# A decoder trunk on one Trainium2 core: one rotary product moved to GpSimd, and the four engines' order in the differential-attention heads rewritten

### What is the reference?

```python
q, k, v = split(x @ w_in, 3)                 # 8 heads; each has two maps of width 64, v of width 128
q = apply_rope(q, cos, sin); k = apply_rope(k, cos, sin)
for each block of 128 queries:
    s = einsum('bqhcd,bkhcd->bhcqk', q_blk, k) * 64 ** -0.5
    s = where(kpos <= qpos, s, -inf)
    p = softmax(s)
    p = p[:, :, 0] - lam * p[:, :, 1]        # the two maps of a head
    o = p @ v
o = rms_norm(o, subln_w) * (1.0 - lambda_init)
return o @ w_out
```

### What was edited?

The product `qk_raw * cos` leaves VectorE's `rope` and becomes `rope_cos` on GpSimd, which starts when `qk_raw` is written; VectorE waits for it (`rope_pool`) before it adds. GpSimd does both products of a head ahead of its v copy. `take` now waits for GpSimd's reading of `qk_raw`. Beside that, the orders of a looped head become:

- TensorE: fill 0, rotate k, fill 1 to 2, scores 0, scores 1, fill 3 to 4, turned_out, fill 5, turn 0, scores 2, values 0, fill 6 to 7, turn 1, scores 3, values 1, fill 8 to 9, turn 2, fill 10, values 2, fill 11 to 12, rotate q, turn 3, fill 13 to 14, values 3, fill 15.
- VectorE: rope k, maxima 0, maxima 1, normed (row_factor and scaled_out in one), mix 0, out_lo, split_lo, mix 1, maxima 2, maxima 3, mix 2, split_lo, mix 3, rope q.
- ScalarE: exps 0, exps 1, out_hi, split_hi, PTs 0, exps 2, PTs 1, exps 3, PTs 2, split_hi, take q, PTs 3, take k.

The last head gets the same order with its own splits, and three entries of `ATT_FILL` are earlier. The number of instructions of every other kind stays. The diff, cut to its core:

```diff
-ATT_FILL = [(1, 0, 0), (7, 0, 1), (8, 0, 2), (9, 0, 3), (10, 1, 0), ...
+ATT_FILL = [(1, 0, 0), (5, 0, 1), (6, 0, 2), (8, 0, 3), (10, 1, 0), ...
...
+            def rope_cos(g, kind):
+                wait_read(pool, kind, T_QK // 2 + g)
+                pool.wait_ge(rope_head, R_DVE0 - RD_N + RD_N * g + (RD["qr"] if kind == 0 else RD["kr"]))
+                nc.gpsimd.tensor_tensor(rope1[kind][:, :], qk_raw[kind][:, :], cos[:, :],
+                                        ALU.mult).then_inc(rope_pool, 1)
...
+            rope_cos(0, 0)
+            rope_cos(0, 1)
             take_v(0)
             with pool.Fori(0, HEADS - 1) as h:
+                for kind in range(2):
+                    rope_cos(h + 1, kind)
                 pool.wait_ge(t_pe, 1 + TP_N * h + TP["pv"])
                 take_v(h + 1)
...
 ScalarE, step
                 exps(0)
+                exps(1)
                 if not (isinstance(h, int) and h == 0):
                     out_hi(h - 1)
-                turned_p(0)
-                exps(1)
                 split_hi(act, C_QK, it, 2 * r + 3)
                 if not more:
                     split_hi(act, C_QK, it, 2 * r + 4)
+                turned_p(0)
+                if not more:
+                    split_hi(act, C_QK, it, 2 * r + 5)
+                exps(2)
                 turned_p(1)
-                exps(2)
...
                 exps(3)
                 turned_p(2)
                 if more:
                     split_hi(act, C_QK, it, 2 * r + 4)
+                    take(h + 1, 0)
...
 VectorE, rope
-                nc.vector.tensor_tensor(rope1[kind][:, :], qk_raw[kind][:, :], cos[:, :], ALU.mult).then_inc(rope_head, 1)
                 nc.vector.tensor_tensor(rope2[kind][:, :], bank[4 + kind][:, :], sin[:, :], ALU.mult).then_inc(rope_head, 1)
                 dve.wait_ge(rope_head, last + RD["rope2 " + name])
+                dve.wait_ge(rope_pool, 2 * g + kind + 1)
...
 VectorE, step
                 rope(h, 1)
-                if not first:
-                    row_factor(h - 1)
                 maxima(0)
-                if not first:
-                    scaled_out(h - 1)
-                mix(0)
                 maxima(1)
                 if not first:
+                    normed(h - 1)
+                mix(0)
+                if not first:
                     out_lo(h - 1)
-                mix(1)
-                maxima(2)
                 split_lo(dve, C_QK, it, 2 * r + 3)
                 if not more:
                     split_lo(dve, C_QK, it, 2 * r + 4)
+                mix(1)
+                maxima(2)
+                if not more:
                     split_lo(dve, C_QK, it, 2 * r + 5)
                 maxima(3)
                 mix(2)
-                if not more:
+                if more:
+                    split_lo(dve, C_QK, it, 2 * r + 4)
+                else:
                     hold_lo(dve, C_ATT_OUT + 4)
                 mix(3)
+                if not more:
+                    hold_lo(dve, C_ATT_OUT + 5)
                 if more:
-                    split_lo(dve, C_QK, it, 2 * r + 4)
                     rope(h + 1, 0)
...
 TensorE, step
-                fill(3, 4)
+                fill(3, 5)
                 if not first:
                     turned_out(h - 1)
-                fill(4, 5)
+                fill(5, 6)
                 turn(0)
                 scores(2)
...
-                fill(5, 7)
+                fill(6, 8)
                 turn(1)
                 scores(3)
                 values(1)
-                fill(7, 11)
+                fill(8, 10)
                 turn(2)
+                fill(10, 11)
+                values(2)
                 fill(11, 13)
-                values(2)
```

More of the change, by code:

```diff
@@ L63 @@
 ATT_AHEAD = HEADS - 2
-ATT_FILL = [(1, 0, 0), (7, 0, 1), (8, 0, 2), (9, 0, 3), (10, 1, 0), (11, 1, 1), (12, 1, 2), (13, 1, 3), (14, 0, 4),
+ATT_FILL = [(1, 0, 0), (5, 0, 1), (6, 0, 2), (8, 0, 3), (10, 1, 0), (11, 1, 1), (12, 1, 2), (13, 1, 3), (14, 0, 4),
             (14, 1, 4), (15, 0, 5), (15, 1, 5)]
@@ L275, in build @@
         t_pe, t_dve, t_act, v_head = sem("t_pe"), sem("t_dve"), sem("t_act"), sem("v_head")
-        rot_pe, rope_head = sem("rot_pe"), sem("rope_head")
+        rot_pe, rope_pool, rope_head = sem("rot_pe"), sem("rope_pool"), sem("rope_head")
         n_pe, n_act, n_dve = sem("n_pe"), sem("n_act"), sem("n_dve")
@@ L835, in take @@
                 if not (isinstance(g, int) and g == 0):
-                    act.wait_ge(rope_head, R_DVE0 - RD_N + RD_N * g + RD[("rope1 q", "rope1 k")[kind]])
+                    act.wait_ge(rope_pool, 2 * g + kind - 1)
                 nc.scalar.activation(qk_raw[kind][:, :], bank[kind][:, :], ACT.Copy,
@@ L1294, in n_own, with normed @@
                 dve.wait_ge(n_dve, ND_N * h + ND[name])
-            def row_factor(h):
+            def normed(h):
                 ms, rstd = att_rms[:, 0, :], att_rms[:, 1, :]
@@ L1302, in row_factor @@
                 nc.vector.scalar_tensor_tensor(rstd, ms, F32_MAX / P, rstd, ALU.is_le, ALU.mult).then_inc(n_dve, 1)
-            def scaled_out(h):
                 n_own(h, "flag")
@@ L1307, in scaled_out @@
                     block_o = att_o[:, qb * P:(qb + 1) * P]
-                    ins = nc.vector.tensor_scalar(block_o, block_o, att_rms[:, 1, qb:qb + 1], None, ALU.mult)
+                    ins = nc.vector.tensor_scalar(block_o, block_o, rstd[:, qb:qb + 1], None, ALU.mult)
                 ins.then_inc(n_dve, 1)
@@ L1364, in step @@
                 mix(2)
-                if not more:
+                if more:
+                    split_lo(dve, C_QK, it, 2 * r + 4)
+                else:
                     hold_lo(dve, C_ATT_OUT + 4)
                 mix(3)
+                if not more:
+                    hold_lo(dve, C_ATT_OUT + 5)
                 if more:
-                    split_lo(dve, C_QK, it, 2 * r + 4)
                     rope(h + 1, 0)
-                else:
-                    hold_lo(dve, C_ATT_OUT + 5)
                 dve.wait_ge(t_pe, 1 + h * TP_N + TP["pv"])
@@ L1387, in _ @@
             step(0, HEADS - 1)
-            row_factor(HEADS - 1)
-            scaled_out(HEADS - 1)
+            normed(HEADS - 1)
             out_lo(HEADS - 1)
@@ L1853, in _ @@
             down(1)
-TA, TA_N = numbered([("exp", 0, 0), ("exp", 0, 1), ("PT", 0), ("exp", 1, 0), ("exp", 1, 1), ("PT", 1), ("exp", 2, 0), ("exp", 2, 1),
-                     ("exp", 3, 0), ("exp", 3, 1), ("PT", 2), ("PT", 3)])
+TA, TA_N = numbered([("exp", 0, 0), ("exp", 0, 1), ("exp", 1, 0), ("exp", 1, 1), ("PT", 0), ("exp", 2, 0), ("exp", 2, 1),
+                     ("PT", 1), ("exp", 3, 0), ("exp", 3, 1), ("PT", 2), ("PT", 3)])
 def mixed(qb):
@@ L1866, in highest @@
     return [("max", qb, c) for c in range(2)]
-TD, TD_N = numbered([*highest(0), *mixed(0), *highest(1), *mixed(1), *highest(2), *highest(3), *mixed(2), *mixed(3)])
+TD, TD_N = numbered([*highest(0), *highest(1), *mixed(0), *mixed(1), *highest(2), *highest(3), *mixed(2), *mixed(3)])
 TP, TP_N = numbered([("sc", 0, 0), ("sc", 0, 1), ("sc", 1, 0), ("sc", 1, 1), ("turn", 0), ("sc", 2, 0), ("sc", 2, 1),
                      ("turn", 1), ("sc", 3, 0), ("sc", 3, 1), ("turn", 2), ("turn", 3), "pv"])
-RD, RD_N = numbered(["rope1 q", "rope2 q", "qr", "rope1 k", "rope2 k", "kr"])
+RD, RD_N = numbered(["rope2 q", "qr", "rope2 k", "kr"])
 ND, ND_N = numbered(["oc", "ms", "inv", "flag", "o", "lo"])
```

### What does the profiler show before the change?

The page is one execution under the profiler, slowest core; times in us unless marked ns, Lnnn a source line. Parts: engine busy times, 40 slices in busy tenths (PEclk is TensorE's granted clock), DMA queues, the critical chain, the costliest instruction groups (busy, mean ns, idle before and its releaser), DMA issues.

```text
span 1576.7 us, 20955 instructions
## 1 busy us (share of the span) xinstructions
PE 1469.5 (93%) x7474; PEld 1204.1 (76%) x7474; DVE 877.4 (56%) x1304; ACT 625.9 (40%) x997; POOL 108.3 (7%) x105
## 2 busy tenths in 40 slices
PE   6899999999888799999999899999886999999997
PEld 5688778887677688888788687666676788887886
DVE  5556655566455466666522634877654666665225
ACT  4743454345512244444412224665512444444120
POOL 4101110111012000000000200000020000000002
PEclk8999999999999899999999999999998999999999
DMA  5211111111020133333422231112201333334321
GB/s 165 65 44 48 47 47 40 47 47 61 27 81 3 52 107 97 98 98 93 141 99 94 67 94 40 41 51 68 94 27 54 99 97 97 93 93 133 107 94 67
DMA packets 157726, 118.85 MB, mean 75 GB/s; under 512 B 5898, under 2 KB 145644, under 8 KB 157676
## 3 DMA queue, kind: packets, MB, share of 16 engines
q1 hardware_dynamic: 157676, 118.17, 24.6%
HBM read 116.04 MB, written 2.11 MB: 75 GB/s over the span
## 4 chain that ended last, share of the span: by engine, by line
PE 76%; DVE 9%; ACT 5%; issue 4%; POOL 2%; DMA 1%; SPq 1%; ACTq 0%; DVEq 0%; POOLq 0%
PE bank L1438 13%; PE bank L1440 13%; PE bank L1439 13%; PE bank L1426 7%; PE bank L1428 7%; PE bank L1427 7%; PE bank L1501 5%; PE bank L1494 3%; PE bank L1776 1%; DVE w_lo L328 1%; PE bank L1794 1%; PE bank L1456 1%; PE bank L1735 1%; DVE x_tok L1173 1%; DVE bn L1177 1%
## 5 line engine op out<-in xcount | busy, mean ns | idle before, releaser
L1438 PE MATMUL bank<-x_hi,w_hi 128*128 128x512 f32 (+1 forms) x1160 | 463.6, 400 | 29.3 <-DVE x_lo L927 25.8
L1440 PE MATMUL bank<-x_hi,w_lo 128*128 128x512 f32 (+1 forms) x1160 | 442.3, 381 | 0.0
L1439 PE MATMUL bank<-x_lo,w_hi 128*128 128x512 f32 (+1 forms) x1160 | 441.4, 380 | 0.0
L328 DVE TENSOR_TENSOR w_lo<-raw,w_hi 128x1024 fp32r<-128x1024 f32 x196 | 246.3, 1259 | 312.6 <-ACT w_hi L323 299.9
L1438 PEld LDWEIGHTS bank<-x_hi,w_hi 128*128 128x128 f32 x1160 | 223.3, 193 | 69.0 <-DVE w_lo L328 24.3
L323 ACT ACTIVATE w_hi<-raw 128x1024 fp32r<-128x1024 f32 x188 | 196.9, 1050 | 191.7 <-PE bank L1428 153.9
L1440 PEld LDWEIGHTS bank<-x_hi,w_lo 128*128 128x128 f32 x1160 | 222.2, 192 | 41.3
L1439 PEld LDWEIGHTS bank<-x_lo,w_hi 128*128 128x128 f32 x1160 | 223.5, 193 | 37.7 <-issue 3.6
L1426 PE MATMUL bank<-w_hi,u_hi 128*128 128x512 f32 x416 | 166.4, 400 | 15.9 <-issue 5.7
L1428 PE MATMUL bank<-w_hi,u_lo 128*128 128x512 f32 x416 | 164.3, 395 | 0.0
L1427 PE MATMUL bank<-w_lo,u_hi 128*128 128x512 f32 x416 | 164.2, 395 | 0.0
(11 more groups left out here) (268 smaller groups left out, 1910.2 us busy)
## 6 DMA issues: line engine op xcount, KB each, us to landing
raw<-in_ffn_w_up SPq DMA_DIRECT2D x88, 512.0 KB, 3.7
raw<-in_ffn_w_down SPq DMA_DIRECT2D x44, 512.0 KB, 3.2
raw<-in_gdn_w_in SPq DMA_DIRECT2D x32, 512.0 KB, 4.1
raw<-in_diff_w_in SPq DMA_DIRECT2D x24, 512.0 KB, 3.7
raw<-in_gdn_w_out SPq DMA_DIRECT2D x8, 512.0 KB, 3.3
raw<-in_diff_w_out SPq DMA_DIRECT2D x8, 512.0 KB, 3.2
x_tok<-in_x SPq DMA_DIRECT2D x4, 512.0 KB, 5.7
ROW<-decay_rows SPq DMA_DIRECT2D x8, 256.0 KB, 4.7
```

The lines of the kernel that those rows point to most:

```text
L328: nc.vector.tensor_tensor(w_lo[:, s, :], raw[:, (base + r) % RAW, :], w_hi[:, s, :].bitcast(F32), ALU.subtract).then_inc(lo_ready, 1)
L1438: nc.tensor.matmul(out, hi, x_hi[:, k, cols], start=(k == 0), stop=False)
L1439: nc.tensor.matmul(out, hi, x_lo[:, k, cols], start=False, stop=False)
L1440: ins = nc.tensor.matmul(out, lo, x_hi[:, k, cols], start=False, stop=last)
```

### How fast was the old version?

| | before |
|---|---|
| median of 3 executions | 1576.54 us (1574.93 to 1578.44) |
| profiled execution, own time | 1578.44 us |
| its span in the trace | 1576.7 us |
| mean granted TensorE clock | 0.976 |
| TensorE busy, share of the span | 1469.5 us, 93% |
| VectorE busy | 877.4 us, 56% |
| ScalarE busy | 625.9 us, 40% |
| GpSimd busy | 108.3 us, 7% |

### What did the forecast say?

TensorE was taken as the bound, with only 0.8 us of waiting per head to win. Six looped heads at 2.8 (16.8), head 0 with its start +1.05 and the last head +1 gave +18.9, so 1595.4 us, range 1587 to 1602.

### Faster or slower?

Change in run time: +1.6%.

The changed kernel is slower: median 1601.67 us (1599.42 to 1604.58, 4 executions) against 1575.74 us (1573.85 to 1578.44), ratio 1.0165 with a 95% interval of 1.0141 to 1.0187, so +22 to +29 us. The profiled executions differ by 22.2 us in span (1598.9 against 1576.7).

A forecast was written before the change was run, and what follows sets the result against it.

The forecast's parts named there:

- Part 1: Rotary chain before scores 0: the k product, hidden on GpSimd behind rotate k, gains 0.61 us per head.
- Part 2: New order in a looped head: six TensorE waits, 2.52 us together, less 0.61, so +1.9 per head.
- B: TensorE waits before values 0 for PTs 0, which stand behind out_hi and split_hi on ScalarE: 0.27 us.
- A: TensorE waits before turned_out, because normed now stands behind maxima 1 on VectorE: 0.65 us.
- F: TensorE waits before turn 3, mix 3 standing behind the second split_lo: 0.66 us, 1.56 with GpSimd's q product.
- D: TensorE waits before values 1 for PTs 1, which now stand behind exps 2 on ScalarE: 0.56 us.
- Part 3: GpSimd's q product beside VectorE holds mix 3's first wide operation by about 0.9 us, making the looped head +2.8.
- The v copy beside a sum: GpSimd's v copy beside VectorE's sum kr: estimated 0.1 to 0.2 us more a head, left out of the sum.
- GpSimd without effect: Rival: the new order costs what it does but GpSimd disturbs nothing, total 1589.1 us; chance 0.22.
- faster: Rival: rotary chain shortened and moved steps stay covered, 4.9 us won, total 1571.6 us; chance 0.05.
- cancelling: Rival: only wait A is real, 0.65 against the 0.61 gained per head, total 1576.8 us; chance 0.04.
- A falling clock: Rival: TensorE's wait of 1.6 us in every head lowers its clock for a while, total 1606 us; chance 0.09.

The follow-up runs named there:

- e1: Kernel before with only the two cos products moved to GpSimd, all orders unchanged: looped head 21.24 us, ratio 0.9966 to the kernel before.
- e6: Changed kernel with PTs 1 put back ahead of exps 2 on ScalarE: looped head 25.10 us, ratio 1.0145 to the kernel before.
- e8: Changed kernel with a looped head's first split_lo put back behind maxima 2 on VectorE: looped head 24.61 us, ratio 1.0128 to the kernel before.
- e4: Changed kernel with mix 3 put back ahead of the second split_lo on VectorE: looped head 23.65 us, ratio 1.0091 to the kernel before.
- e5: Changed kernel with normed put ahead of maxima 1 on VectorE: looped head 24.41 us, ratio 1.0113 to the kernel before.
- e3: Changed kernel with the q product back on VectorE, only the k product on GpSimd: looped head 24.42 us, ratio 1.0118 to the kernel before.
- e2: Changed kernel with both cos products back on VectorE, so the new order alone: looped head 25.01 us, ratio 1.0140 to the kernel before.

### Why was the prediction right, and what it missed?

- The number: 1601.67 lies only 0.3 inside the upper end of the range, 6 above the likeliest time, and outside the 1591 to 1600 that the prediction gave as its own uncertainty. The mechanism accounts for the 22.2 us of the profiled pair, which would have given 1598.7; the other 3.7 of the 25.9 are the spread of executions, and that they stopped 0.3 short of the range's end is luck.
- What bounds a head (one wait of 0.7 for the rotary sum, all else covered): right. e1 takes out that one step, and TensorE is busy 21.09 of 21.23.
- Part 1, the k product on GpSimd gains 0.61: right, 0.66 in e1. From rotate k to scores 0 it is 2.63 in the changed kernel, 3.23 before.
- Part 2, the order costs six waits: each is there, B barely, and each place from A to F comes within 0.25 us of the forecast; their sizes are less exact (D 0.29 for 0.56, F 1.22 for 1.56). e6 and e8 show that they are links of one chain and not terms of a sum, which the walk had in it; e4 and e5, which take out the last and the first link, give their wait back whole.
- Part 3, the q product holds mix 3: right. I put it at 0.9; e3 has 0.67. GpSimd ended at 17.02 of the head instead of 16.65, but mix 3's operation ended only 0.28 behind it, not its full 0.55. The 1.97 of the split in the earlier trace rows I had read as the doing of the product at 177.75 alone; in that trace another GpSimd product (L552) starts at 176.39, 0.39 ahead of the split, and lasts 1.28, so the split was the held one first. The Trainium skill (GPSIMD Engine Reference, 8. Key points) names contention with VectorE's operations with two SBUF inputs or in a 2-port mode. The trace agrees for split_lo and `Pm`, which have two and held GpSimd's product; the tensor_scalar has one SBUF input, and whether it ran in such a mode no row says, only that it grows by 0.07 per 128 columns where `Pm` grows by 0.13.
- The v copy beside a sum, which the prediction named and left out of its sum: in the looped heads they hardly meet (the copy ended at 1039.31, the sum `kr` began at 1039.26, at its usual 0.69). In head 0 of the changed kernel they do, and the copy is the one that is held, 1.07 instead of 0.61; the sum `qr` itself was held by the k product before it, 0.92 instead of 0.69:

```profile
963.51 1.28 POOL L576 TENSOR_TENSOR rope<-qk_raw,cos 128x512 f32<-128x512 f32 x1 [4.09 <-ACT qk_raw L848]
...
964.42 0.92 DVE L1302 TENSOR_TENSOR qr<-rope,rope 128x512 f32<-128x512 f32 x1
...
964.73 1.07 POOL L581 COPY vh<-v_tok 128x512 f32<-128x512 f32 x1
```

- The mis-sized term is the looped head: 2.8 in the sum, 3.19 measured, so 19.1 for six heads instead of 16.8. Its waits were forecast at 3.42 and measured at 2.6. The walk left out what a wait costs beside its length. turned_out takes 0.67 in the chain where it took 0.44, turn 1 0.44 where 0.22, turn 2 0.56 where 0.33, turn 3 0.66 where 0.44: four times 0.22. Values 1, which waits as well, is the fifth: in the kernel before it starts 0.16 ahead of the end of the matmuls in front of it and takes 0.66, in the changed kernel it takes 0.71 and overlaps nothing. In the timeline of before:

```profile
1039.06 0.28 PE L1779 MATMUL bank<-causal,ident 128*128 128x128 bf16 x2
1039.18 0.66 PE L1794 MATMUL bank<-vh,PTs 128*128 128x128 f32 x4
```

So most of the 0.22 is lost overlap: without a wait the next matmuls begin under the last ones. With five of them, 2.6 + 1.1 - 0.6 is 3.1, and the new list has one more unit that follows other work (0.75 instead of 0.69); that makes the 3.2 measured. The trace of before had the row: in the last head, where turned_out waited, it took 0.67 as well.

```profile
1120.99 0.67 PE bank L1743 x4
```

- Head 0: 1.81 more than before (forecast 1.65), its start 0.96 earlier (0.6). The last head: 33.07 against 31.59, +1.5 (+1), with the two waits of 2.0 and 3.0 (forecast 2.1 and 3.0). Its clock fell further than before, to 0.90 on the mean, yet TensorE's busy time stayed (25.68 against 25.66) and the whole +1.5 is idle time: the granted clock is below 1.00 from 4 to 12 us into that head, and 3 of these are the wait for `w_lo` itself:

```profile
PE bank L1434 <- DVE w_lo L328: 3.0, 1, 3.0
PE bank L1751 <- DVE att_o L1317: 2.0, 1, 2.0
```

- Stage by stage that is -0.96 + 1.81 + 19.1 + 1.48 = 21.4 of the profile's 22.2; the rest lies outside the heads, 1.4 ahead of the first rotation and -0.7 behind the last turned_out, where the two kernels are the same. The timed median moved by 25.9, 3.7 more than the profiled executions: the profiled one of the kernel before was its slowest, 2.7 above its median of 1575.74, and that of the changed kernel 1.0 below its own. The interval's lower end is 22.2.
- The rivals: GpSimd without effect is out by e3; faster and cancelling are out by the result, and e2 says why: the order costs 3.1 a head where the product gives 0.6 back. A falling clock in the looped heads is out: each has a granted clock of 1.00, with one wait of 1.22 and four shorter ones.

### What carries over to other kernels?

Where several in-order engines hand work round, check a new order by walking one period with durations from the trace and asking at each handoff who is there first; busy shares say nothing of it, and removing one wait is worth what its chain gives, anything from nothing (e6) to more than itself (e4, e5). Each wait that the walk finds costs the bound engine its length and about 0.2 us more here. Move work to a second engine first without touching the order, and look at which instructions then read SBUF beside it: the same product cost nothing in one place and 0.7 us a head in another.

### What did the hardware show beside that?

- A GpSimd product of 128x512 float32 with two SBUF inputs (1.28 us alone) and a VectorE operation from SBUF hardly run together, and the one that started first goes first: GpSimd 1.72 when it starts under a split_lo, 1.57 when it starts 0.2 behind `Pm` 2; the tensor_scalar of 512 columns 1.30 instead of 0.55, the one of 384 columns 1.07 instead of 0.48, behind GpSimd. The two held ones end 0.28 and 0.23 behind GpSimd's recorded end, some 0.25 less than they take alone, so by these rows GpSimd lets go about 0.25 ahead of that end (an estimate). An operation with one input in PSUM was not held: L1298 at 0.69, of which 0.2 lie beside the k product.
- A wait for a transpose's operand cost TensorE 0.22 us beyond its length, for two, three and four transposes alike: the transposes take 0.06 more (turn 1 0.44 against 0.38 in the timelines), and the 0.16 or so by which they otherwise overlap the matmuls ahead are gone.
